# A transformer layer on eight cores: four parts of the work reordered around z's first copies, the first maximum and the first gate tiles, and GpSimd multiplying the pooled input in VectorE's place

### Which function is being tuned?

```python
z = rms_norm(h, attn_norm_g) @ w_in                 # (1040, 512 + 384 + 256 + 32)
u_pool, c_q, c_kv, k_rope = split(z)
# mixer: for windows 2, 4, 8, 16, each on 128 of the 512 columns
p = mean_over_window(u_pool) - u_pool
y_pool = einsum('blgc,gcd->blgd', p, w_pool) * pool_scale
# latent attention
q = rms_norm(c_q, g) @ w_q_b
k_nope, v = split(rms_norm(c_kv, g) @ w_kv_b)
# norms by head, rotary parts, causal softmax(q k / sqrt(96)) v
h = h + concat(y_pool, y_mla) @ w_out
g = rms_norm(h, ffn_norm_g)
h = h + (silu(g @ w_gate) * (g @ w_up)) @ w_down
```

### Which lines change?

Five things. The block of x with tiles 4 and 5 becomes two blocks of one tile (512 KB each instead of 1024 KB), with the copies and sums of z's tile 1 ahead of the split of tile 4. The product of the pooled input u with the norms rb goes from VectorE to GpSimd, ahead of the windows. The first maximum goes ahead of the low part of the last value tile. The low part of the second FFN tile goes from VectorE to GpSimd and is made in halves, its high part too, and the high part of the first FFN tile goes ahead of the turned output of the last pair of heads. The transposes of h2 are split: the first four go ahead of the last mix_out, the last four behind the first gate tile, with the sum of h2's second half and the low part of the third FFN tile between VectorE's two groups of low parts.

```diff
--- before.py
+++ after.py
@@ -81,8 +81,8 @@
 N_RAW = RAW_MIX + 1
 RAW_CYCLE = (0, 1, RAW_FREE[2], RAW_FREE[0], RAW_FREE[1]) + RAW_MID + RAW_HEADS + RAW_LAST
 
-ON_POOL = range(T_POOL + 1, T_FFN + 1)
-IN_HALVES = range(T_OUT, T_FFN + 1)
+ON_POOL = range(T_POOL + 1, T_FFN + 2)
+IN_HALVES = range(T_OUT, T_FFN + 2)
 
 
 def raw_slot(n):
@@ -127,7 +127,7 @@
 
 
 
-BLOCKS = [(0,), (1,), (2,), (3,), (4, 5), (6, 7, 8)]
+BLOCKS = [(0,), (1,), (2,), (3,), (4,), (5,), (6, 7, 8)]
 N_BLOCKS = len(BLOCKS)
 BLOCK_W = [(META if 0 in tiles else 0) + sum(rows_of(t) for t in tiles) for tiles in BLOCKS]
 
@@ -509,7 +509,6 @@
         rb_done = sem("rb_done")
         rb_ready = sem("rb_ready")
         u_done = sem("u_done")
-        u_ready = sem("u_ready")
         p_ready = sem("p_ready")
         p_hi_ready = sem("p_hi_ready")
         p_lo_ready = sem("p_lo_ready")
@@ -662,9 +661,10 @@
             load_x(2)
             load_x(3)
             load_x(4)
+            load_x(5)
             load_w(T_Q)
             load_w(T_Q + 1)
-            load_x(5)
+            load_x(6)
             sp.dma_start(w_k[2][:, :, :], io["w_kvb"][:, :, 0:HEADS * NOPE]).then_inc(w_k_landed, 16)
             sp.dma_start(w_v[2][:, :, :], io["w_kvb"][:, :, HEADS * NOPE:]).then_inc(w_v_landed, 16)
             sp.dma_start(gains[:, :], io["rope_gains"]).then_inc(tables_landed, 16)
@@ -786,7 +786,9 @@
             def windows(step):
 
                 g = GROUP_ORDER[step]
-                pool.wait_ge(u_ready, step + 1)
+                pool.wait_ge(u_folded, step + 1)
+                pool.wait_ge(rb_ready, 1)
+                link(pool.tensor_tensor(u[:, :], u[:, :], rb[:, :], ALU.mult))
                 src = u
                 for level in range(g + 1):
                     shift = 2 ** level
@@ -947,14 +949,15 @@
             split_x(2)
             split_x(3)
             take_z(0)
+            take_z(1)
             split_x(4)
-            take_z(1)
+            split_x(5)
             split_hi(T_Q)
             take_z(2)
             split_hi(T_Q + 1)
             zT_high(0)
             take_z(3)
-            split_x(5)
+            split_x(6)
             take_z(4)
             zT_high(1)
             split_w_kvb()
@@ -1174,10 +1177,11 @@
                     probT_high(h, part)
                 split_hi(*SPLIT_WITH_HEADS[h])
             turned_high(2)
+            for half in range(2):
+                split_hi(T_FFN, half)
             turned_high(3)
             for half in range(2):
-                split_hi(T_FFN, half)
-            split_hi(T_FFN + 1)
+                split_hi(T_FFN + 1, half)
 
             def g_high(k):
                 a.wait_ge(h2T_done, k + 1)
@@ -1339,14 +1343,15 @@
             low_x(2)
             low_x(3)
             z_stats(0)
+            z_stats(1)
             low_x(4)
-            z_stats(1)
+            low_x(5)
             split_lo(T_Q)
             z_stats(2)
             split_lo(T_Q + 1)
             zT_low(0)
             z_stats(3)
-            low_x(5)
+            low_x(6)
             z_stats(4)
             zT_low(1)
             for i, w in enumerate((w_k, w_v)):
@@ -1478,12 +1483,6 @@
                 d.wait_ge(*((u_done, step + 1) if step < POOL_GROUPS - 1 else (w_used, T_POOL + 2)))
                 d.tensor_reduce(u[:, :], ps[:, pool_bank(step), 0:2 * OWN].rearrange("p (a c) -> p c a", a=2),
                                 AX.X, ALU.add).then_inc(u_folded, 1)
-
-            def scale_input(step):
-
-                d.wait_ge(u_folded, step + 1)
-                d.wait_ge(rb_ready, 1)
-                d.tensor_tensor(u[:, :], u[:, :], rb[:, :], ALU.mult).then_inc(u_ready, 1)
 
             def pooled_low():
                 d.wait_ge(p_hi_ready, 1)
@@ -1538,7 +1537,6 @@
             key_factor(5)
             fold_input(0)
             key_factor(6)
-            scale_input(0)
             key_norm(5)
             key_norm(6)
             kT_low(3)
@@ -1547,20 +1545,17 @@
             values_low(2)
             fold_input(1)
             values_low(3)
-            scale_input(1)
             kT_low(5)
             key_factor(7)
             key_sums(8)
             key_norm(7)
             fold_input(2)
-            scale_input(2)
             key_factor(8)
             key_norm(8)
             values_low(4)
             kT_low(6)
             values_low(5)
             fold_input(3)
-            scale_input(3)
             values_low(6)
             kT_low(7)
             kT_low(8)
@@ -1615,8 +1610,8 @@
                 d.tensor_tensor(ya_lo[:, pair, :], ps[:, b, c], ya_hi[:, pair, :].bitcast(F32), ALU.subtract)\
                     .then_inc(ya_lo_ready, 1)
 
+            take_max(0)
             values_low(8)
-            take_max(0)
             mixed()
             for h in range(HEADS):
                 if h >= 2:
@@ -1638,14 +1633,17 @@
             add_parts(HEADS - 1)
             scale_fold(HEADS - 1)
             turned_low(3)
-            for half in range(2):
+            def add_input(half):
 
                 c = slice(512 * half, 512 * (half + 1))
                 d.wait_ge(*((mixed_out, 1) if half == 0 else (w_used, T_OUT + 4)))
                 d.tensor_tensor(h2[:, c], ps[:, MIXED_BANKS[half], :], x_own[:, c], ALU.add).then_inc(h2_ready, 1)
+
+            add_input(0)
             for k in range(KT):
                 if k == KT // 2:
-                    split_lo(T_FFN + 1)
+                    add_input(1)
+                    split_lo(T_FFN + 2)
                 d.wait_ge(g_hi_ready, k + 1)
                 d.scalar_tensor_tensor(out=gT_lo[:, k, :], in0=ps[:, H2_BANKS[k % 4], 0:P],
                                        scalar=cols[:, C_FFN + k:C_FFN + k + 1], in1=gT_hi[:, k, :].bitcast(F32),
@@ -1653,7 +1651,6 @@
             d.wait_ge(h2_sq_done, 2)
             link(d.tensor_tensor(ms_h[:, :], ss_h[:, 0:1], ss_h[:, 1:2], ALU.add))
             d.tensor_scalar(ms_h[:, :], ms_h[:, :], 1.0 / D, EPS, ALU.mult, ALU.add).then_inc(ms_h_ready, 1)
-            split_lo(T_FFN + 2)
             split_lo(T_FFN + 3)
             d.wait_ge(h2_root_ready, 1)
             d.reciprocal(r2[:, :], r2[:, :]).then_inc(r2_ready, 1)
@@ -2108,22 +2105,25 @@
                 for half in range(2):
                     mix_out(k, half)
             turn_out(3)
+            def turn_h2(half):
+
+                pe.wait_ge(h2_ready, half + 1)
+                for i in range(4):
+                    k = 4 * half + i
+                    if half == 1:
+
+                        pe.wait_ge(g_lo_ready, i + 1)
+                    pe.transpose(ps[:, H2_BANKS[i], 0:P], h2[:, P * k:P * (k + 1)], ident[:, :]).then_inc(h2T_done, 1)
+
             for half in range(2):
                 for k in (5, 6, 7):
                     last = mix_out(k, half)
                     if half == 1 and k % 2 == 1:
                         last.then_inc(w_used, 1)
+                    if half == 1 and k == 6:
+                        turn_h2(0)
                 if half == 0:
                     last.then_inc(mixed_out, 1)
-
-            for half in range(2):
-                pe.wait_ge(h2_ready, half + 1)
-                for i in range(4):
-                    k = 4 * half + i
-                    if half == 1:
-
-                        pe.wait_ge(g_lo_ready, i + 1)
-                    pe.transpose(ps[:, H2_BANKS[i], 0:P], h2[:, P * k:P * (k + 1)], ident[:, :]).then_inc(h2T_done, 1)
 
             def gate_up(c, part, kind):
 
@@ -2174,6 +2174,8 @@
                 else:
                     last = gate_up(c, part, kind)
                 last.then_inc(w_used, 1)
+                if n == T_FFN:
+                    turn_h2(1)
                 for x in range(LAST + 1):
                     if n == turn_after(x):
                         turn_act(x)
```

More of the change, by code:

```diff
@@ L2126, in _ @@
                     pe.transpose(ps[:, H2_BANKS[i], 0:P], h2[:, P * k:P * (k + 1)], ident[:, :]).then_inc(h2T_done, 1)
+            for half in range(2):
+                for k in (5, 6, 7):
+                    last = mix_out(k, half)
+                    if half == 1 and k % 2 == 1:
+                        last.then_inc(w_used, 1)
+                    if half == 1 and k == 6:
+                        turn_h2(0)
+                if half == 0:
+                    last.then_inc(mixed_out, 1)
             def gate_up(c, part, kind):
```

### What did one profiled run look like?

How to read it: one execution, slowest core, us unless ns; L and a number is a source line. 1 busy time by engine, 2 the same in 40 slices (tenths; PEclk the granted TensorE clock), 3 DMA queues, 4 the chain that set the end, 5 groups by cost and what they waited for, 6 DMA issues and landing times.

```text
span 240.6 us, 3649 instructions; the slowest of 8 cores (239.0 to 240.6 us)
## 1 busy us (share of the span) xinstructions
PE 228.2 (95%) x1304; PEld 196.8 (82%) x1304; DVE 194.9 (81%) x314; ACT 174.0 (72%) x251; POOL 62.9 (26%) x72
## 2 busy tenths in 40 slices
PE   6997999999888999999999989999999999999994
PEld 6996999977767886789989767888888888888983
DVE  1784998688999999879996379989969959959682
ACT  2756978988898476598886399969649569388440
POOL 3000042039679484037565370000000000000000
PEclk9999999999999999999999999999999999999999
DMA  6999999681000550997500699999999999999202
GB/s 177 281 334 338 303 336 329 235 273 77 3 0 1 173 223 3 278 302 293 177 0 0 198 282 323 345 346 351 343 349 349 336 354 342 345 347 342 119 0 87
DMA packets 10145, 55.90 MB, mean 232 GB/s; under 512 B 1392, under 2 KB 1648, under 8 KB 4880
## 3 DMA queue, kind: packets, MB, share of 16 engines
q1 hardware_dynamic: 10096, 55.67, 69.2%
q0 software_dynamic: 32, 0.00, 0.0%
HBM read 55.15 MB, written 0.52 MB: 231 GB/s over the span
## 4 chain that ended last, share of the span: by engine, by line
PE 54%; DVE 7%; ACT 7%; POOL 4%; issue 3%; DMA 2%; DVEq 0%; ACTq 0%
PE ps L1697 14%; PE ps L1699 14%; PE ps L1698 14%; PE ps L2055 4%; PE ps L2042 3%; POOL w_lo L810 2%; DMA w_raw<-in_w 2%; ACT w_hi L864 2%; PE ps L1998 1%; PE ps L1999 1%; ACT vv L1020 1%; PE ps L1995 1%; PE ps L2151 1%; DVE neg_max L1572 1%; DVE w_lo L1255 1%
## 5 line engine op out<-in xcount | busy, mean ns | idle before, releaser
L1255 DVE TENSOR_TENSOR w_lo<-w_raw,w_hi 128x2048 fp32r<-128x2048 f32 x32 | 71.7, 2288 | 6.3 <-ACT w_hi L864 6.3
L864 ACT ACTIVATE w_hi<-w_raw 128x2048 fp32r<-128x2048 f32 (+2 forms) x44 | 72.4, 1693 | 0.1
L810 POOL TENSOR_TENSOR w_lo<-w_raw,w_hi 128x1024 fp32r<-128x1024 f32 (+1 forms) x15 | 30.6, 2055 | 27.9 <-ACT w_hi L864 27.9
L1697 PE MATMUL ps<-w_hi,gT_hi 128*128 128x512 f32 (+1 forms) x96 | 36.5, 380 | 0.3 <-DVE w_lo L1255 0.3
L1699 PE MATMUL ps<-w_hi,gT_lo 128*128 128x512 f32 (+1 forms) x96 | 35.9, 374 | 0.0
L1698 PE MATMUL ps<-w_lo,gT_hi 128*128 128x512 f32 (+1 forms) x96 | 35.9, 374 | 0.0
L1697 PEld LDWEIGHTS ps<-w_hi,gT_hi 128*128 128x128 f32 x96 | 18.1, 188 | 3.9 <-DVE w_lo L1255 0.7
L1699 PEld LDWEIGHTS ps<-w_hi,gT_lo 128*128 128x128 f32 x96 | 18.0, 188 | 3.4
L1698 PEld LDWEIGHTS ps<-w_lo,gT_hi 128*128 128x128 f32 x96 | 18.1, 188 | 3.2
L1215 ACT ACTIVATE actT_hi<-ps 128x512 fp32r<-128x512 f32 (+1 forms) x6 | 3.4, 563 | 22.4 <-PE ps L2151 22.4
L1697 PE MATMUL ps<-w_hi,actT_hi 128*128 128x512 f32 x44 | 17.5, 397 | 0.0
(11 more groups left out here) (242 smaller groups left out, 568.7 us busy)
## 6 DMA issues: line engine op xcount, KB each, us to landing
w_raw<-in_w SPq DMA_DIRECT2D x39, 1024.0 KB, 14.2
x_rows<-in_x_rows SPq DMA_DIRECT2D x7, 512.0 KB, 8.0
w_raw<-in_w SPq DMA_DIRECT2D x3, 768.0 KB, 16.7
x_raw<-in_x SPq DMA_DIRECT2D x3, 512.0 KB, 10.5
w_kv_raw<-in_w_kv SPq DMA_DIRECT2D x2, 576.0 KB, 6.5
x_raw<-in_x SPq DMA_DIRECT2D x1, 1104.0 KB, 20.1
x_raw<-in_x SPq DMA_DIRECT2D x1, 1024.0 KB, 15.0
x_raw<-in_x SPq DMA_DIRECT2D x1, 576.0 KB, 7.1
```

What stands on the lines that cost most here:

```text
L810: pool.tensor_tensor(w_lo[s][:, c], w_raw[s][:, c], w_hi[hi_slot(n)][:, c].bitcast(F32), ALU.subtract).then_inc(w_lo_on_pool, 1)
L864: last = a.activation(w_hi[hi_slot(n)][:, c], w_raw[s][:, c], ACT.Copy, scale=gain)
L1255: last = d.tensor_tensor(w_lo[s][:, 0:w], w_raw[s][:, 0:w], w_h[:, 0:w].bitcast(F32), ALU.subtract)
L1697: pe.matmul(out, l_h, r_h, start=first, stop=False)
```

### How long did it take before?

| | before |
|---|---|
| time, median of 3 runs | 243.05 us (241.7 to 244.33) |
| time of the profiled execution | 242.46 us |
| its span, slowest core | 240.6 us (cores 239.0 to 240.6) |
| granted TensorE clock | 0.999 to 1.0 on all cores |
| TensorE matmul busy | 228.2 us, 95% |
| VectorE busy | 194.9 us, 81% |
| ScalarE busy | 174.0 us, 72% |
| GpSimd busy | 62.9 us, 26% |
| TensorE busy in us 16 to 22 | 4.72 of 6.00 |
| VectorE busy in us 68 to 84 | 15.12 of 16.00 |
| VectorE busy in us 84 to 96 | 11.52 of 12.00 |
| TensorE busy in us 130 to 142 | 10.98 of 12.00 |
| TensorE busy in us 150 to the end | 87.37 of 90.60 |

### What was predicted before the run?

TensorE, busy 95% of the span, was taken as the bound, so only its few waits could be given back. Gains of 0.8 + 0.7 + 0.5 = 2.0 us from 243.05 gave 241.0 us, 8 times in 10 between 238.9 and 242.6.

### Faster or slower?

The kernel now needs 1.0% less time.

| | before | after |
|---|---|---|
| time, median of 4 runs each | 242.88 us (241.7 to 244.33) | 239.75 us (239.55 to 241.95) |
| ratio of the runs | 1 | 0.990, 95% interval 0.9855 to 0.9946 |
| span of the median core, in the profiled execution | 239.55 us | 237.5 us |
| VectorE busy | 194.9 us | 191.9 us |
| GpSimd busy | 62.9 us | 69.9 us |

What follows compares the result with a forecast made beforehand.

Steps and rivals of the forecast that it cites:

- The z stage: Start of the kernel: copying z's tile 1 ahead of the split removes TensorE's 1.76 us wait at the transposes; gain 0.8 us.
- the waits for row loads: In the z stage: could swallow the gain there, named only within the strongest way to be slower, about 245.5 us.
- The stretch to the first scores: Up to the first attention scores, VectorE fullest: four products of 0.30 us move to GpSimd; gain 0.7 us.
- VectorE's short waits: Up to the first scores: expected to swallow part of the 1.2 us taken from VectorE.
- the moved maximum: Up to the first scores: put into VectorE's 0.81 us wait for ScalarE, it keeps the rest from being lost.
- The price of GpSimd's product: Up to the first scores: GpSimd takes each of four products at about 0.45 us, against VectorE's 0.30 us.
- The turn to the FFN: From heads to FFN: earlier first gate tile and a 2.24 us low part off VectorE; gain 0.5 us.
- The cap: Turn to the FFN: fourth tile's low part, ended at 150.80 us behind ScalarE's splits and squares, limits the gain to 0.5 us.
- The early start of the first gate tile: Turn to the FFN: ScalarE's high part some 3 us earlier, gate tile from about 141.3 us between the transpose groups.
- Carried to the end: Rest of the FFN: long and bound by TensorE, it carries the 0.5 us gained at the turn to the end.
- The way to be slower: h2's later second half delays FFN tiles three and four 2 us more, z gain lost: about 245.5 us; slower chance 0.05.

### Why was the prediction nearly right in its sum, and where its terms were off?

The prediction was 241.0 us with 238.9 to 242.6, from three gains of 0.8, 0.7 and 0.5 us; measured were 239.75 us, 2.4 us less by the ratio of 0.990. The direction and the size of the sum held, but in part by luck: one term was too large on most cores and two too small, and the errors cancelled. It gave faster by over 1% a chance of 0.42 and no change within 1% one of 0.53; the ratio lies on that border.

**The main cause.** Work that VectorE had in full stretches went to GpSimd, which had gaps. With only the products of the pooled input moved to GpSimd in the old kernel, the stretch from the root of the norms (ScalarE's, at the end of the z stage) to the second maximum of the attention scores fell from 48.92 to 48.20 us. With only the changes around the FFN made in the old kernel, the stretch from VectorE's first add of h2 to its second gate product fell from 28.69 to 27.88 us; with the second FFN tile's low part put back on VectorE in the changed kernel that stretch was 28.62 us, so GpSimd taking this low part carries 0.73 of the 0.80 us. These two moves give about 1.45 us of the 2.3 us by which the stretches up to the last sum became shorter. The rest is the first maximum ahead of the last value tile's low part, worth 0.2 to 0.3 us, and the z stage.

**The z stage, forecast 0.8 us, gave 0.3 to 0.4 us on a middle core.** This is the step that failed. It read TensorE's wait of 1.76 us and ScalarE's of 1.02 us from the page of the profile, which shows the slowest core, and took that core for the kernel. The other cores' traces were there to be read. TensorE's busy time in us 14 to 28, for cores 3, 1 and 7 of the kernel before (start and end, length, busy time of TensorE, and so on):

```profile
14.00:28.00 14.00, 12.24 (x93) 12.00 (x92) 9.49 (x26) 10.07 (x18) 0.00 (x0) 1.00 1.00 319
...
14.00:28.00 14.00, 13.35 (x102) 13.11 (x101) 10.16 (x26) 10.25 (x18) 0.00 (x0) 1.00 0.97 306
...
14.00:28.00 14.00, 13.88 (x106) 13.64 (x105) 10.84 (x28) 10.45 (x19) 0.00 (x0) 1.00 0.98 303
```

The waits are 1.76, 0.65 and 0.12 us, the median of the eight is 0.70, and the root followed at 52.10, 50.95 and 50.47 us. So about 0.7 us was to be had on a middle core. What came of it can't be read from single executions: the median core's root stood at 51.07, 51.44, 50.90 and 51.00 us in the four kernels with the old z stage, and at 50.66, 50.94, 51.18 and 51.35 in four with the new one (tiles 4 and 5 in blocks of their own, z's tile 1 copied ahead of their split) and all loads in full. All executions together say more. With only this new z stage in the old kernel, the median core's span was 239.62 us against 239.65, and 0.25 us more of it lies behind the last sum, so 0.3 us were gained ahead of that. For the changed kernel with the transposes together, and for it with the low part back on VectorE, the spans of 238.20 and 238.78 us against 239.90 give an estimate of 0.4 and 0.3 us for the z stage, once the gains of the stretches behind the root and what comes back behind the last sum are taken off. The time goes by the slowest core, where the same part measured 0.7 us (interval 0.1 to 1.3), so on the metric itself 0.8 us is not excluded.

The rest was taken back behind TensorE's wait. In the changed kernel six of eight cores had ScalarE wait for rows of x. With half of the rows' and of x_own's bytes not loaded these waits were gone, and the root came at 50.20 us, 0.46 to 1.15 us earlier than in the three executions of the full loads. The prediction had named the waits for row loads, but only as a remote chance.

**The stretch to the first scores, forecast 0.7 us, gave 1.06** (48.92 to 47.86 us from root to second maximum). I had let VectorE's short waits swallow part of the 1.2 us of four products. They swallowed almost nothing of three of them: 0.87 of 0.90 us went between the first and the fourth pooling input, with the products moved and nothing else. The fourth product brought nothing, and 0.14 us more was given back behind the fourth pooling input; with the first maximum moved too, that stretch became 0.18 us shorter instead. So the moved maximum kept the rest from being lost, as forecast. Moved alone, it came 0.90 us earlier and the second maximum 0.23, since the wait for ScalarE that it went into became one for TensorE's scores. The price of GpSimd's product had been put at 0.45 us, which no row showed; it was 0.50 us.

**The turn to the FFN, forecast 0.5 us, gave 0.80.** I had said that the fourth FFN tile's low part, which ended at 150.80 us on the slowest core, would cap the gain, as VectorE's list waits on ScalarE there. But TensorE did not wait for that tile. It waited for the third one's, core 1 before:

```profile
140.69 1.93 ACT L864 ACTIVATE w_hi<-w_raw 128x2048 fp32r<-128x2048 f32 x1
...
144.72 1.97 ACT L864 ACTIVATE w_hi<-w_raw 128x2048 fp32r<-128x2048 f32 x1
...
145.18 4.48 DVE L1255 TENSOR_TENSOR w_lo<-w_raw,w_hi 128x2048 fp32r<-128x2048 f32 x2
...
147.51 0.50 PE L1697 MATMUL ps<-w_hi,gT_hi 128*128 128x512 f32 x1 [0.21 <-DVE w_lo L1255]
```

ScalarE had the third tile's high part done at 142.62 us, and VectorE began its low part only at 145.18, as the second tile's low part and the second group of low parts of h2 stood ahead of it. It was done 9.97 us behind the first add of h2 (at 137.49), and TensorE went on at 147.51. The fourth tile's low part, in the same row, was done 12.17 us behind the first add, and TensorE needed it at 12.93 only. After, with the second tile's low part on GpSimd, the third tile's was done 7.28 us behind the first add (at 136.05), and TensorE took that tile at 8.45 without a wait and the fourth at 11.51, right behind its low part (11.45). The cap came one tile later than forecast: at the fifth tile TensorE waited 0.25 us for a low part that VectorE could begin only when ScalarE's high part was there, and it began that tile 14.82 us behind the first add, where it was 15.73 before. So the chain through ScalarE does bind, as forecast, but only after 0.9 us. The early start of the first gate tile, which the prediction put first, is the smaller part: with all eight transposes together again and TensorE waiting 0.70 us at them, the changed kernel lost only 0.22 us of the stretch.

**Carried to the end.** That the FFN bound by TensorE hands a gain on unchanged was right: 70.06 us from the second gate product to the last sum before, 70.01 after, and within 0.06 us of that in all seven kernels.

**The way to be slower** did not occur: the later second sum of h2 (2.94 us behind the first, not 2.08) cost nothing, as VectorE and ScalarE had waits of 0.5 to 0.9 us there to put it in.

### What carries over to other kernels?

A page of the slowest core shows the waits of the core whose loads fell worst; read the same stretch on every core before a wait goes into a sum, and look at what the engine behind it waits for next. When two engines feed a third, first find the piece that the third one really waits for, here the third tile's low part and not the fourth's. Then compare the end of the feeder's piece with the start of the reader's: if the reader starts later than the feeder is done, its own list is what binds. Work taken from that list is gained until the next wait is met: here 0.87 us of three products of 0.30 us, but only 0.8 us of a low part of 2.24 us. GpSimd took both at 1.6 to 2.1 times VectorE's price. A stretch that moves by half a microsecond between executions of the same code, as the z stage does here, needs many executions and not one trace of each kernel.

### What did the runs show of the hardware?

**TensorE's clock after a wait.** In one execution of the old kernel with only the products of the pooled input moved to GpSimd, a block of x landed late on core 0 and TensorE waited 2.7 us at the transposes of z. Its trace by stretches of 2 us (the third number from the end is the granted clock, as a share of 2.4 GHz):

```profile
22.00:24.00 2.00, 0.25 (x2) 0.25 (x3) 1.49 (x2) 2.00 (x4) 0.00 (x0) 1.00 1.06 343
24.00:26.00 2.00, 2.00 (x15) 2.00 (x14) 1.75 (x7) 2.00 (x6) 0.00 (x0) 0.79 0.91 279
26.00:28.00 2.00, 2.00 (x10) 2.00 (x9) 2.00 (x6) 2.00 (x5) 0.00 (x0) 0.50 0.91 303
28.00:30.00 2.00, 2.00 (x15) 2.00 (x14) 1.97 (x8) 1.33 (x4) 0.00 (x0) 0.85 1.03 316
30.00:32.00 2.00, 2.00 (x17) 2.00 (x16) 1.97 (x8) 1.67 (x3) 0.00 (x0) 1.00 0.99 348
```

The clock fell to the lower level (0.50, so 1.2 GHz) though TensorE was busy again from 24 us on, and in us 26 to 28 it made 10 matmuls where it made 17 in us 30 to 32. This core's root came at 54.89 us, against 51.44 for the median core, 3.45 us later for a wait some 2 us longer than the usual. In another execution, of the old kernel with only the changes around the FFN, a wait of 2.7 us at the same place left the clock at 1.00 throughout. The Trainium skill, in "TensorE: Matmul & The Clock Gate", section "Part 1: The HAM clock gate", names 1.2 GHz as the clock gate's idle state and 2.4 GHz as its busy one; the trace agrees with 0.50 and 1.00, and 0.79 and 0.85 fit stretches that lie across a change of state.

Core 7 of the changed kernel's profiled execution is a case of the same kind: x_own landed late (ScalarE's square at 37.10 us, not 34.15), TensorE waited 2.4 us, the granted clock was 0.50 in us 42 to 44, and the core ended 2.9 us behind the rest. In the runs of kernels with the old z stage, 14 of 71 had a core more than 1.5 us behind the median core; with the new one, 3 of 32. In 14 of these 17 the late core's mean granted clock was 0.991 to 0.993, and 0.999 or 1.0 in the other three, so most of them are cases of this kind. That is too few to say that the new z stage makes such cases rarer, and it is left open.

**VectorE beside GpSimd.** The third FFN tile's low part took 2.77 to 2.83 us on all eight cores of the changed kernel, where it overlaps the last 0.66 us of GpSimd's work (core 1: GpSimd's last half ends at 141.19, VectorE's begins at 140.53), and 2.29 us on all eight with the transposes of h2 together, where it begins after GpSimd is done. In the kernel before, the second tile's low part overlapped GpSimd's work by 0.19 to 0.25 us and took 2.34 to 2.40 us. So 0.5 us of 0.66 us shared was lost to VectorE, while GpSimd lost next to nothing: its last half took 2.41 to 2.44 us with the overlap and 2.38 to 2.42 without. It cost nothing here, since the fourth tile's low part then waited 0.58 us for ScalarE. The Trainium skill says in "GPSIMD Engine Reference", section "1. Specifications", that GpSimd's SBUF interfaces are shared with VectorE, and that VectorE instructions with two SBUF inputs contend for them; the low part is such an instruction, and the trace agrees.
